# mLSTM norm sums of heads 0 to 2: channel tiles added on GpSimd, rounded matmuls, and a later place for the square sum

### Which function is being tuned?

```python
def ml_output(h, o, norm_w, w_out):
    B, H, L, _ = h.shape
    mu = jnp.mean(h, axis=-1, keepdims=True)
    var = jnp.mean(jnp.square(h - mu), axis=-1, keepdims=True)
    hn = (h - mu) * lax.rsqrt(var + EPS) * norm_w.astype(jnp.float32)[:, None, :]
    hn = hn.transpose(0, 2, 1, 3).reshape(B, L, ML_V).astype(o.dtype)
    return (jax.nn.sigmoid(o) * hn) @ w_out
```

### What does the change do?

For heads 0 to 2, GpSimd adds the two channel tiles (of hO, later of the squares) into one, ScalarE casts the sum to its high part, GpSimd subtracts for the low part, and TensorE sums both over the partitions with a rounded matrix of ones. They lie in unused columns of the weight buffers. Head 3 keeps its fp32 sums. The mean moves behind all slices of the first early unit, ScalarE's squares behind the copy and cast of that unit; the square sum moves behind the states on TensorE, and the root behind the copy of the states on ScalarE. A few semaphores are merged; what waits for what stays the same there.

```diff
 def _ml_uses():
-        order.append(("t", 5 * h + 1))
+        order += [("t", 5 * h + 1), ("n", h)]
         if h:
             order.append(("s", h - 1))
-        order += [("n", h), ("t", 5 * h + 2), ("t", 5 * h + 3)]
+        order += [("t", 5 * h + 2), ("t", 5 * h + 3)]
...
+            onesm = sb("onesm", [P, P], F32R, s)
+            pair_sum = [wraw[k][:, D:D + HALF] for k in range(2)]
+            pair_hi = [whi[k][:, D:D + HALF] for k in range(2)]
+            pair_lo = [wlo[k][:, D:D + HALF] for k in range(2)]
...
 # GpSimd
-            split_run(U_MLIN + 2 + KT, 6 * ML_HEADS - 2 - KT, D)
+            def pair_add(x, y, ready):
+                pool.wait_ge(*ready)
+                for c in range(2):
+                    last = nc.gpsimd.tensor_tensor(pair_sum[c], x(c), y(c), ALU.add)
+                last.then_inc(pair_added, 1)
+            def pair_split(n):
+                pool.wait_ge(pair_high, n + 1)
+                for c in range(2):
+                    last = nc.gpsimd.tensor_tensor(pair_lo[c], pair_sum[c], pair_hi[c].bitcast(F32), ALU.subtract)
+                last.then_inc(pair_low, 1)
+            for v in range(2 + KT, 6 * ML_HEADS):
+                split_one(U_MLIN + v, D)
+                for h in range(1, ML_HEADS):
+                    if v == _ml_unit("v1", h) + 2:
+                        pair_add(lambda c: hO[:, 0, cols_of(c)], lambda c: hO[:, 1, cols_of(c)], (mo_free, 3 * h))
+                        pair_split(2 * h - 2)
+                        pair_add(lambda c: ss[:, cols_of(c)], lambda c: rs[:, c, :], (msq_ready, h))
+                        pair_split(2 * h - 1)
...
 # TensorE
+            def pair_total():
+                for c in range(2):
+                    mm(mT[:, c, 0:HALF], onesm[:, :], pair_hi[c], start=True, stop=False)
+                    last = mm(mT[:, c, 0:HALF], onesm[:, :], pair_lo[c], start=False, stop=True)
+                last.then_inc(mt_full, 1)
             def m_mean(h):
+                if h + 1 < ML_HEADS:
+                    pe.wait_ge(pair_low, 2 * h + 1)
+                    m_wait(("c", h))
+                    pair_total()
+                    return
...
             def m_square_sum(h):
+                if h + 1 < ML_HEADS:
+                    pe.wait_ge(pair_low, 2 * h + 2)
+                    m_wait(("s", h))
+                    pair_total()
+                    return
...
                     m_turn_v(h, 0)
+                    early(0, range(3, 8))
                     m_mean(h - 1)
-                    early(0, range(3, 8))
                     m_turn_v(h, 1)
...
                 early(1, range(0, 3))
-                if prev:
-                    m_square_sum(h - 1)
                 m_values(h, 0)
                 early(1, range(3, 5))
                 m_states(h)
+                if prev:
+                    m_square_sum(h - 1)
...
 # ScalarE
+            def pair_cast(n):
+                act.wait_ge(pair_added, n + 1)
+                for c in range(2):
+                    last = nc.scalar.copy(pair_hi[c], pair_sum[c])
+                last.then_inc(pair_high, 1)
...
                     m_turned(h, 0)
+                    pair_cast(2 * (h - 1))
                     m_exps(h, 2)
                     m_v_hi(h, 0)
+                    early(0)
                     m_squares(h - 1)
-                    early(0)
                     m_v_hi(h, 1)
                     m_turned(h, 1)
+                    pair_cast(2 * (h - 1) + 1)
                     m_sigmoid(sig[:, :, :])
-                    m_rstd(h - 1)
...
                 m_exps(h, 3)
                 m_states(h)
+                if prev:
+                    m_rstd(h - 1)
...
 # VectorE
+            ts(onesm[:, :], ones[:, :], 1.0, None, ALU.mult)
```

More of the change, by code:

```diff
@@ L355, in hybrid_step @@
         spread_in, masked = sem("spread_in"), sem("masked")
+        pair_added, pair_high, pair_low = sem("pair_added"), sem("pair_high"), sem("pair_low")
         part_used, part_hi, part_lo = sem("part_used"), sem("part_hi"), sem("part_lo")
@@ L372, in hybrid_step @@
         row_copied, row_turned = sem("row_copied"), sem("row_turned")
-        cond_ready, cond_padded, ones_ready = sem("cond_ready"), sem("cond_padded"), sem("ones_ready")
+        cond_steps, ones_ready = sem("cond_steps"), sem("ones_ready")
         h_hi, h_ready = sem("h_hi"), sem("h_ready")
@@ L383, in hybrid_step @@
         out_done, y_ready = sem("out_done"), sem("y_ready")
-        lam_prod, lam_exp = sem("lam_prod"), sem("lam_exp")
+        lam_steps = sem("lam_steps")
         sc_done, nmax_ready, exp_ready, att_ready = (sem(n) for n in ("sc_done", "nmax_ready", "exp_ready", "att_ready"))
@@ L393, in hybrid_step @@
             sem(n) for n in ("o_full", "o_free", "osq_ready", "onorm", "rms_ready"))
-        (wg_in, wg_clear, tri_in, wgh_ready, wg_ready, g_done, g_copied, gate_steps, ln_ready, gx_ready,
+        (wg_in, wg_steps, tri_in, g_done, g_copied, gate_steps, ln_ready, gx_ready,
          gq_ready, ab_ready, mt_full, mt_free, ms_done, ma_ready, mk_ready, me_ready, mat_hi, mo_full, mo_free,
@@ L398, in hybrid_step @@
             sem(n) for n in (
-                "wg_in", "wg_clear", "tri_in", "wgh_ready", "wg_ready", "g_done", "g_copied", "gate_steps", "ln_ready", "gx_ready", "gq_ready", "ab_ready", "mt_full", "mt_free", "ms_done", "ma_ready", "mk_ready",
+                "wg_in", "wg_steps", "tri_in", "g_done", "g_copied", "gate_steps", "ln_ready", "gx_ready", "gq_ready", "ab_ready", "mt_full", "mt_free", "ms_done", "ma_ready", "mk_ready",
                 "me_ready", "mat_hi", "mo_full", "mo_free", "msq_ready", "mrstd", "mconv", "msilu", "mq_hi",
@@ L944, in _ @@
             pe.wait_ge(ones_ready, 1)
-            pe.wait_ge(cond_padded, 1)
+            pe.wait_ge(cond_steps, 2)
             ada_block(0)
@@ L1361, in gate_half @@
                 if i == 0:
-                    pe.wait_ge(wg_ready, 1)
+                    pe.wait_ge(wg_steps, 3)
                 for j in FULL:
@@ L1550, in _ @@
             act.wait_ge(vec_in, 16)
-            fn(cond[:, :, :].rearrange("p a b -> p (a b)"), vec[:, V_COND:V_COND + 2 * KT], ACT.Silu).then_inc(cond_ready, 1)
+            fn(cond[:, :, :].rearrange("p a b -> p (a b)"), vec[:, V_COND:V_COND + 2 * KT], ACT.Silu).then_inc(cond_steps, 1)
             def build(j):
@@ L1708, in _ @@
             nc.scalar.preload_act_table_set("natural_log_exp_and_others")
-            act.wait_ge(lam_prod, 1)
-            fn(lam[:, 2:4], lam[:, 0:2], ACT.Exp).then_inc(lam_exp, 1)
+            act.wait_ge(lam_steps, 1)
+            fn(lam[:, 2:4], lam[:, 0:2], ACT.Exp).then_inc(lam_steps, 1)
             load_cache(0)
@@ L1732, in _ @@
             act.wait_ge(wg_in, 16)
-            act.wait_ge(wg_clear, 1)
+            act.wait_ge(wg_steps, 1)
             for r, c in GCOL:
                 last = nc.scalar.copy(wgh[:, :, r:r + 4], wgf[:, :, c:c + 4])
-            last.then_inc(wgh_ready, 1)
+            last.then_inc(wg_steps, 1)
             norm(1, h_tile, spare=U_MLIN)
@@ L2041, in pad_cond @@
                 dve.drain()
-                dve.wait_ge(cond_ready, 1)
-                nc.vector.tensor_copy(t[:, :, PAD:PAD + 2], cond[:, :, :]).then_inc(cond_padded, 1)
+                dve.wait_ge(cond_steps, 1)
+                nc.vector.tensor_copy(t[:, :, PAD:PAD + 2], cond[:, :, :]).then_inc(cond_steps, 1)
             def build_lo(j):
@@ L2295, in _ @@
             dve.drain()
-            nc.vector.tensor_reduce(lam[:, 0:2], lamp[:, :, :], AX.X, ALU.add).then_inc(lam_prod, 1)
+            nc.vector.tensor_reduce(lam[:, 0:2], lamp[:, :, :], AX.X, ALU.add).then_inc(lam_steps, 1)
             ts(lam[:, 6:7], vec[:, V_SUB:V_SUB + 1], 1.0 - LAM_INIT, None, ALU.mult)
-            dve.wait_ge(lam_exp, 1)
+            dve.wait_ge(lam_steps, 2)
             stt(out=lam[:, 4:5], in0=lam[:, 3:4], scalar=-LAM_INIT, in1=lam[:, 2:3], op0=ALU.add, op1=ALU.subtract)
@@ L2468, in _ @@
             dve.drain()
-            ts(wgh[:, :, :], wgl[:, :, :].bitcast(F32), 0.0, None, ALU.mult).then_inc(wg_clear, 1)
+            ts(wgh[:, :, :], wgl[:, :, :].bitcast(F32), 0.0, None, ALU.mult).then_inc(wg_steps, 1)
             gate_columns()
-            dve.wait_ge(wgh_ready, 1)
+            dve.wait_ge(wg_steps, 2)
             for r, c in GCOL:
                 last = tt(wgl[:, :, r:r + 4], wgf[:, :, c:c + 4], wgh[:, :, r:r + 4].bitcast(F32), ALU.subtract)
-            last.then_inc(wg_ready, 1)
+            last.then_inc(wg_steps, 1)
             layer_norm(1, U_MLIN - KT, 5 * KT, third=U_MLIN + 2)
             nc.vector.memset(vc[:, MDV:MDV + 2], 1.0)
+            ts(onesm[:, :], ones[:, :], 1.0, None, ALU.mult)
             nc.vector.memset(gnb[:, :], 0.0)
```

### What does the profiler show before the change?

How to read it: one execution, slowest core, us unless ns; L and a number is a source line. 1 busy time by engine, 2 the same in 40 slices (tenths; PEclk the granted TensorE clock), 3 DMA queues, 4 the chain that set the end, 5 groups by cost and what they waited for, 6 DMA issues and landing times.

```text
span 1761.5 us, 30168 instructions
## 1 busy us (share of the span) xinstructions
PE 1697.9 (96%) x11440; PEld 1597.5 (91%) x11440; DVE 1075.4 (61%) x1758; ACT 703.1 (40%) x1142; POOL 637.4 (36%) x317
## 2 busy tenths in 40 slices
PE   6999999899999999999999999999999999999996
PEld 4888888598998999899998899998999999999996
DVE  2677677757765515667458554644878761477824
ACT  4455455536323212323237454654462321233324
POOL 4212212256433433332455222124745333233344
PEclk8999999999999999999999999999999999999998
DMA  9312222521354223453221212211202222222221
GB/s 363 127 55 69 70 62 58 207 96 49 146 213 168 83 73 108 160 211 129 83 69 44 67 56 76 75 49 48 91 25 78 77 78 78 71 73 71 85 83 60
DMA packets 59768, 170.96 MB, mean 97 GB/s; under 512 B 7944, under 2 KB 20488, under 8 KB 59664
## 3 DMA queue, kind: packets, MB, share of 16 engines
q1 hardware_dynamic: 51584, 163.33, 26.7%
q10 hardware_dynamic: 8080, 6.18, 1.1%
HBM read 161.07 MB, written 4.74 MB: 94 GB/s over the span
## 4 chain that ended last, share of the span: by engine, by line
PE 69%; DVE 10%; DVEq 5%; ACT 5%; issue 4%; POOL 4%; ACTq 1%; DMA 1%; SPq 1%; POOLq 0%
PE pj L759 57%; POOL wlo L630 3%; PE mO L1244 2%; DVEq L2309 2%; PE psO L1011 2%; DVE pr L2323 1%; PE pfrow L784 1%; ACT pr L1580 1%; POOL ss L644 1%; PE mO L759 1%; PE mS L1200 1%; PE psS L976 1%; DVEq L2322 1%; PE st_va L759 1%; DVE sm L2310 1%
## 5 line engine op out<-in xcount | busy, mean ns | idle before, releaser
L591 POOL TENSOR_TENSOR wlo<-wraw,whi 128x1024 fp32r<-128x1024 f32 (+1 forms) x118 | 305.2, 2587 | 761.6 <-ACT whi L1386 759.5
L759 PE MATMUL pj<-Hh,whi 128*128 128x320 f32 x2192 | 523.6, 318 | 10.6 <-ACT Hh L1561 4.0
L759 PE MATMUL pj<-Hh,wlo 128*128 128x320 f32 x2192 | 506.7, 310 | 0.0
L759 PE MATMUL pj<-Hl,whi 128*128 128x320 f32 x2192 | 504.2, 311 | 0.0
L759 PEld LDWEIGHTS pj<-Hh,whi 128*128 128x128 f32 x2192 | 366.5, 189 | 36.0 <-issue 25.8
L759 PEld LDWEIGHTS pj<-Hh,wlo 128*128 128x128 f32 x2192 | 370.3, 189 | 0.3
L759 PEld LDWEIGHTS pj<-Hl,whi 128*128 128x128 f32 x2192 | 369.0, 189 | 0.3
L1386 ACT CAST whi<-wraw 128x1024 fp32r<-128x1024 f32 (+1 forms) x168 | 187.2, 1114 | 265.4 <-PE pj L759 227.6
L2229 DVE SCALAR_TENSOR_TENSOR fcv<-fus,vec,fcv 128x127 f32<-128x127 f32 (+1 forms) x176 | 222.4, 1305 | 15.1 <-issue 15.1
L2091 DVE SCALAR_TENSOR_TENSOR X<-pj,mods,X 128x128 f32<-128x128 f32 (+5 forms) x114 | 43.1, 434 | 206.9 <-PE pj L759 206.8
L759 PE MATMUL pj<-Gh,whi 128*128 128x320 f32 x704 | 168.5, 310 | 0.8 <-POOL wlo L630 0.8
(11 more groups left out here) (372 smaller groups left out, 2414.2 us busy)
## 6 DMA issues: line engine op xcount, KB each, us to landing
wraw<-in_w_up SPq DMA_DIRECT2D x84, 512.0 KB, 3.5
fwr<-in_w_ada SPq DMA_DIRECT2D x56, 512.0 KB, 5.8
wraw<-in_w_dn SPq DMA_DIRECT2D x32, 704.0 KB, 4.0
wraw<-in_w_qkv SPq DMA_DIRECT2D x24, 512.0 KB, 3.5
wraw<-in_w_mlin SPq DMA_DIRECT2D x24, 512.0 KB, 3.4
awr<-in_w_ada SPq DMA_DIRECT2D x16, 512.0 KB, 10.3
awr<-in_w_ada SPq DMA_DIRECT2D x16, 256.0 KB, 7.8
wraw<-in_w_wo SPq DMA_DIRECT2D x8, 512.0 KB, 3.5
```

Of the source, the lines that this page charges most:

```text
L591: nc.gpsimd.tensor_tensor(wlo[k][:, 0:width], wraw[k][:, 0:width], whi[k][:, 0:width].bitcast(F32), ALU.subtract).then_inc(w_lo, 1)
L759: last = mm(out[:, c, 0:HALF], w, x[:, j, c * HALF:(c + 1) * HALF], start=(j == 0 and n == 0), stop=(j == n_k - 1 and n == 2))
```

### How long did it take before?

| | |
|---|---|
| time, median of 3 | 1761.39 us (1760.81 to 1762.2) |
| profiled execution, its own time | 1763.27 us |
| its span | 1761.5 us |
| mean granted TensorE clock | 0.99 |
| TensorE matmul busy | 1697.9 us (96%) |
| VectorE busy | 1075.4 us (61%) |
| ScalarE busy | 703.1 us (40%) |
| GpSimd busy | 637.4 us (36%) |
| TensorE busy in 1030 to 1190 us | 159.2 of 160 us |

### What was expected?

TensorE, nearly always busy in heads 1 to 3, was taken as the bound. From 1761.4 us, 1.8 net stall, 2.1 clock and 1.2 head 3 were added: 1766.5 us, range 1759.5 to 1771.

### What happened to the run time?

The kernel now needs 1.0% more time.

| kernel | median us | runs | ratio to the kernel before | 95% interval |
|---|---|---|---|---|
| before | 1761.80 | 4 | | |
| changed | 1779.88 (1776.99 to 1783.99) | 4 | 1.0103 | 1.008 to 1.0125 |

The change makes the kernel 18.1 us slower. The profiled execution took 1783.99 us, its span 1782.2 us, 20.7 us more than the span of before.

The account below looks back on a forecast made before the run.

Parts of the forecast that it names:

- the main mechanism: Heads 1 to 3: the square sum behind the states waits for ScalarE's copy out of mT, losing 0.6 us more than gained.
- The gain of the shorter sums: TensorE, mLSTM heads 1 to 3: rounded sums save 1.3 to 1.6 us for each of six, 8.7 us in all.
- The idle time: TensorE, through the states near 1051.9, stands idle almost 4 us per head until ScalarE's state copy ends near 1055.6.
- the additions and splits fit GpSimd's idle time: GpSimd, mLSTM heads: its additions and splits for the summed tiles fit its idle time; no cost was given for them.
- The lower clock: TensorE after the idle time: a lower granted clock costs 0.7 us per head, 2 us in all.
- Head 3: No next head's projection covers it: later root and final products delay the second value product by about 1.2 us.
- The way to the other side: ScalarE copies states 2.5 us earlier, stall a good 1 us, clock holds: 1755 us; chance of over 0.2% faster 0.14.

Follow-up runs that it names:

- the kernel with both repairs: Against the changed kernel, ScalarE copies the states before the exponentials and GpSimd's next weight split waits for VectorE's score block 2; 1771.59 us, 1.0062 of before.

### Why the prediction missed

The prediction had the direction and the main mechanism, and missed the size: 1766.5 us, at most 1771, against 1779.9 measured.

**Main cause.** The square sum was moved behind the state matmuls, which write the same PSUM tile, so TensorE waits until ScalarE has copied the states out: 5.4 us in each of three heads, 16.3 us of idle time that the kernel before does not have. With sum and root back at their old places and all else of the change kept, the kernel was 0.16% slower than before instead of 1.03%. With the new places but the old fp32 sums it was still 0.71% slower. From head 1 to head 2 TensorE needed 66.0 us before and 71.0 us after the change, from head 2 to head 3 66.0 and 71.3 us.

**The gain of the shorter sums** was said to be 8.7 us. In head 1, from the turn of the head's first score block to the start of the states, TensorE needed 19.7 us before and 16.0 after, 3.7 us less. The rounded square sum, four matmuls 0.15 us apart at the full clock, now comes behind the states and takes 0.6 us of that back. That leaves 3.1 us per head, or 9.2 us for three heads by the measure of head 1. This term was right within half a microsecond. The loss was in what followed.

**The idle time** was said to be almost 4 us per head; it was 5.4. The states were done when the prediction had them, but the copy ended 2.0 us later than it had said (1057.6 instead of 1055.6, counted from the same start of the head). The step that failed is the statement that the additions and splits fit GpSimd's idle time, taken to mean that they cost nothing. They fit it, but they push the split of the next weight unit from before to beside the short operations that VectorE runs for the score block. One of these, 128x2, took 2.24 us instead of 0.16 and another 0.76, each ending together with a GpSimd subtraction. The exponentials on ScalarE wait for VectorE's result, which the prediction did not have in its chain, and the copy and the square sum wait behind them. With that split held back the operation took 0.16 us again, the wait fell to 3.4 us, from head 1 to head 2 it was 68.1 us instead of 71.0, and the kernel was 0.37% slower than before instead of 1.03%. By the Trainium skill (SBUF — State Buffer, "Who interferes with whom") a VectorE instruction with two SBUF inputs and a GpSimd instruction that reads SBUF contend for a port pair that is an exclusive lock; the trace agrees, as in head 1 both end within 0.01 us of each other.

**The lower clock** was said to cost 0.7 us per head. Behind the wait in head 1 matmul pairs started 0.53 us apart instead of 0.29 for the eight pairs up to 1066 us, and the four sums 0.27 instead of 0.15: 2.4 us. Head 2 shows the same over nine pairs, 2.7 us, head 3 about 1.3 us: 6.4 us against 2.1. This term was mis-sized too: it came from a window in which TensorE was still busy for 2.7 of 4 us, and after 5.4 us with nothing to do the clock stayed down for 5 to 6 us in heads 1 and 2.

**Head 3** was said to lose 1.2 us at the second value product. Those waits grew from 2.1 to 4.2 us, so 2.1.

**The sum** of what the trace shows is 16.3 + 6.4 + 2.1 - 9.2 = 15.6 us. A further 3.1 us of the profiled span's 20.7 are there before head 1, and come from 60 to 80 us, at a clock of 0.74 against 1.00. Of the change only merged semaphores act that early. Other kernels of this study, which all have these semaphores, had 0.74, 0.91 or 1.00 there, and what decides it stays open. The rest, about 2 us, was not taken apart; most of it lies in head 3 and behind it, since heads 1 and 2 lose 5.0 and 5.3 us and what is left of the 20.7 is 7.3 us.

**The way to the other side** was that ScalarE reaches the copy 2.5 us earlier, which would give 1755 us. A kernel in which it copies before the exponentials came close to that, with a wait of 1.8 us and no low clock between 1040 and 1080 us, and took 1771.5 us. The wait had moved: the value products waited 8.6 us in all instead of 4.2, for the low part of the turned score blocks (mAl), which VectorE makes behind the final products, and these in turn wait for the later root. So the prediction also took one stall for the whole cost of the later place. The root's place costs too, as soon as the first stall is shortened.

What stays open: how much of the 18 us is the blocked port and how much the place cannot be given as two shares. The early copy alone gave 0.61% and the held split alone 0.66%, but both together gave 0.41%, no more than either. Of the 5.0 us that head 1 loses, the held split took away 2.9 us and the old place of sum and root 4.0 us, which is more than there is to lose: the waits overlap and turn into one another. With the split held a head still loses 2.1 us, where the prediction had 1.3 us (0.6 us of wait beyond the gain, and 0.7 us of clock).

### What carries over to other kernels?

When an operation moves behind another user of the same buffer, follow the release of that buffer through the whole order of the engine that empties it, and the engines which that one waits for. Work given to an engine with idle time also shifts that engine's other work: ask beside what the shifted work will run. A cheaper operation pays only where its operand is early; here rounding the mean alone, whose operand was ready in time, gave 2 us (ratio 0.999), and with the square sum rounded too, at its old place, TensorE waited 2.2 us per head for its operand and the ratio was 1.0016.

### What did the runs show of the hardware?

- A VectorE operation on 128x2 elements took 2.24 us beside a GpSimd subtraction of 2.36 us, and 0.16 us when that subtraction was held back. One of the same size that reads one of its operands from PSUM took its usual 0.15 us beside a GpSimd subtraction.
- In the kernel with both repairs the two engines took turns by whole instructions: a GpSimd subtraction that takes 2.4 us alone took 3.0, and a VectorE product of 0.82 us took 3.0.
- After 5.4 us without work TensorE's clock was at 1.2 GHz for 5 to 6 us of matmuls in heads 1 and 2; after waits of 1.8 us in the same place it stayed at 2.4 GHz in both.
- The same wait does not always have the same effect: with the square sum at its old place TensorE waited 2.2 us in each head, and the lowest granted clock in the 4 us windows read behind it was 0.67 in head 1, 1.00 in head 2 and 0.54 in head 3.
